# One decode step of a hybrid decoder on one core: cached sample values as the moving operand in column groups, and the prompt's softmax scaling on GpSimd

## The chip, the cores and the metric

The kernel runs on one core of a Trainium2 chip. The metric is device microseconds of one execution, median of several runs; smaller is better. The engines are named as in the profile: PE (TensorE matmul; PEld is its weight load), DVE (VectorE), ACT (ScalarE), POOL (GpSimd) and SP (SyncE, which issues the DMAs).

## What is computed

A two-layer decoder step for one prompt of 1024 tokens and 8 sample sequences of 4 new tokens each, all in fp32 (weights and activations of the large products are split into a high and a low part). Layer 0 mixes tokens with a convolution, layer 1 with dilated window attention of three branches (g = 0, 1, 2: dilation 1, 4, 16; four heads each). Only the attention matters here:

```python
# prompt: blocks of 128 queries against one or two blocks of 128 keys
s = jnp.einsum('nbqhd,nbkhd->nbhqk', qb, kk) * HEAD_DIM ** -0.5
logits = jnp.where(valid, s + bias, NEG_INF)
lse = jax.nn.logsumexp(logits, axis=-1)
p = jnp.exp(logits - lse[..., None])
o = jnp.einsum('nbhqk,nbkhd->nbqhd', p, vv)
# samples: 32 queries against 128 cached keys (and the new ones) of each branch
s = jnp.einsum('nthd,ntmhd->nhtm', q, kg) * (HEAD_DIM ** -0.5)
lse = jax.nn.logsumexp(where(valid, s + bias, NEG_INF), axis=-1)
o = jnp.einsum('nhtm,ntmhd->nthd', exp(logits - lse), vg)
# then both: softmax of the three branches' lse weighs the three o, and @ w_o
```

## The kernel before

The program is written out per engine, in order, with semaphores between engines. It runs layer 0, the query, key and value projections, `attention`, the output projection `wo`, and the FFN of layer 1. The large products take 128x128 weights and 352 moving columns (helper line L270).

The attention stage is one loop over n = 0 to 23 that every engine walks in its own order. n stands for u = n // 4 (branch u % 3, head pair j = u // 3) and q = n % 4, which names two blocks of 128 queries. A block of branch 0 has two blocks of keys (its first has one), every second one of branch 1 has two, and those of branch 2 have one. For each n:

- PE `scores(n)` (L1600) makes the logits in PSUM, two iterations ahead; DVE `logits(n)` (L1201) adds the bias, takes the maximum and writes SBUF, and L1206 negates the maximum; ACT `exps(n)` (L992) takes the exponential in place and its row sums.
- DVE `inverse_sums(n)` (L1223) inverts the sums, and DVE `normalise(n)` (L1216) multiplies the exponentials by them: four instructions of 128x128 or 128x256.
- PE `turn(n)` (L1615) transposes the result into PSUM; ACT and DVE copy half each to `pt` (`turned_away`, L611 and L612); PE `values(n)` (L1632) multiplies by V into two halves of 64 output partitions; DVE `values_away` (L1237, L1239) takes that out every second n.

DVE's order in iteration n is turned_away(n), inverse_sums(n+1), normalise(n+1), logits(n+2), and then values_away and the steps that weigh the branches. PE's is turn(n), scores(n+2), sample values, values(n). After values(14) PE runs `natural(0)` (L1641, L1645), and in n = 17 to 19 `spread` (L1659), whose results DVE multiplies in (`weigh`, L1277). At n = 21 DVE writes the low parts of the first head pair (L1282) and `samples_out` (L1288 to L1292).

The sample group's cached values come in 18 units of 512 KB (16 for branches 1 and 2, one sample each; 2 for branch 0, four samples each) through four slots `w_raw`. In iterations 1 to 18 PE's `sample_values` (L1672, L1677) multiplies one unit: for each token and head pair the 128x128 values are the loaded weights, and only the token's probabilities move, two columns (eight in branch 0):

```python
mm = e.matmul(bank[7][:, cc:cc + 2], w_raw[s][:, t * 256 + pr * P:t * 256 + pr * P + P],
              pc[:, cc:cc + 2], start=False, stop=(m == 17), skip_group_check=True)
```

`pc` is the transposed probabilities, copied from PSUM by DVE (L1312) ahead of the loop; `pn` (L1313) those of the new keys, which PE multiplies first (L1692). The trace records each fp32 product twice, so 8 products of `sample_values` stand as x16.

POOL splits weights (L252, L256: `put`) and is idle in the attention loop: its next task, the splits of `wo`, waits for the first three low parts that DVE writes at n = 21. SP refills a slot once PE has used it.

Of the kernel before, what the change touches and what calls it, by code (L numbers as in the profile page):

```python
# [100 lines left out]
def program(nc, ins, outs):  # L101
    with ExitStack() as ctx:
# [97 lines left out]
        vn = at("vn", [TSAM, 768], F, o_t + 1536)  # L200
        pc = at("pc", [P, 384], F, o_t + 4608)
        pn = at("pn", [TSAM, 384], F, o_t + 6144)
# [382 lines left out]

        handoff = sem("sample_handoff")
        key_in = [sem(f"key_in{i}") for i in range(3)]
        key_done, key_read = sem("key_done"), sem("key_read")
# [243 lines left out]
        def _(e):  # L832
# [51 lines left out]
            for k in (1, 2):  # L884
                for s in range(4):
                    put(e, "kv", s, k)
            e.wait_ge(at_["o_ready"], 3)
            for k in range(2):
# [299 lines left out]
        def dve_attention(e):  # L1188
# [19 lines left out]

            def normalise(n):
                u, q = n // 4, n % 4  # L1210
                e.wait_ge(at_["rs"], n + 1)
                for hp in range(2):
                    for i in range(2):
                        b = 2 * q + i
                        lo = 0 if PREV[u % 3][b] else P
                        last = e.tensor_scalar(lg[n % 4][:, hp, i, lo:256], lg[n % 4][:, hp, i, lo:256],  # L1216
                                               rsum[:, u, hp, b:b + 1], None, ALU.mult)
                last.then_inc(at_["norm"], 1)

            def inverse_sums(n):  # L1220
# [58 lines left out]
            def outputs_lo(j):  # L1279
                for gg in range(3):  # L1280
                    e.wait_ge(at_["hi"], 3 * j + gg + 1)
                    e.tensor_tensor(o_lo[:, 2 * gg + j, 0:TP], orows[j][gg][:, :], o_hi[:, 2 * gg + j, 0:TP].bitcast(F),  # L1282
                                    ALU.subtract).then_inc(at_["o_ready"], 1)

            def samples_out():
                e.wait_ge(att_used[1], 5)
# [291 lines left out]
        def pe_attention(e):  # L1578
# [83 lines left out]

            def sample_values(n):
                s, k = n % 4, n // 4
                e.wait_ge(landed[s], 16 * (n_land("att", s, k) + 1))
                m = n
                for pr in range(2):
                    if m < 16:
                        g, q0 = 1 + m // 8, TS_ * (m % 8)
                        for t in range(TS_):  # L1670
                            cc = ((2 * g + pr) * TSAM + q0 + t) * 2
                            mm = e.matmul(bank[7][:, cc:cc + 2], w_raw[s][:, t * 256 + pr * P:t * 256 + pr * P + P],  # L1672
                                          pc[:, cc:cc + 2], start=False, stop=(m == 17), skip_group_check=True)
                    else:
                        for nn in range(4):
                            cc = (pr * TSAM + TS_ * (4 * (m - 16) + nn)) * 2
                            mm = e.matmul(bank[7][:, cc:cc + 8], w_raw[s][:, nn * 256 + pr * P:nn * 256 + pr * P + P],  # L1677
                                          pc[:, cc:cc + 8], start=False, stop=(m == 17), skip_group_check=True)
                mm.then_inc(att_used[s], 1)

# [10 lines left out]
            for c in range(6):  # L1691
                e.matmul(bank[7][:, 64 * c:64 * c + 64], vn[:, P * c:P * c + P], pn[:, 64 * c:64 * c + 64],  # L1692
                         start=(c == 0), stop=False, skip_group_check=True)
            for n in range(NQ):
# [6 lines left out]
                if n == 15:  # L1701
                    e.wait_ge(at_["sub"], 1)
                if 1 <= n < 19:
                    sample_values(n - 1)
                values(n)
# [243 lines left out]
def cache_units(caches):  # L1949

    units = []
    for kv in range(2):
        for g in (1, 2):
            d = DIL[g]

            c = caches[g][:, :, kv].reshape(NS, P, d, 256)[:, :, 0:TS_]
            for n in range(NS):
# [101 lines left out]
```

## Time and profile before

| | before |
|---|---|
| median of 3 runs | 2727.31 us (2725.45 to 2729.66) |
| span of the profiled execution | 2733.5 us |
| PE, DVE, ACT, POOL busy over the span | 94%, 47%, 35%, 34% |
| mean granted clock of PE | 0.952 of full speed |
| chain that ended last | PE 80%, DVE 6%, no wait that the profile shows 4%, DMA 3%, POOL 2% |

The span runs from the first to the last instruction of the one execution that was profiled; no other time of that execution is given. A granted clock of 1.0 is 2.4 GHz and 0.5 is 1.2 GHz. An idle engine off the chain costs nothing, and a busy share over the whole span says little of the attention stage, which takes some 180 of the 2730 us.

### The profile page before, as it was taken

The page shows a single profiled execution, that of the slowest core. Times are in us where ns is not written, and L with a number is a line of the kernel's source. Part 1 is how long each engine was busy: PE and PEld are TensorE (multiplying, and loading weights), DVE is VectorE, ACT ScalarE, POOL GpSimd, SP SyncE. Part 2 cuts the span into 40 slices and gives each one's busy share as a digit, 9 for nine tenths or more (in the row PEclk, how much of TensorE's full clock was granted, in tenths as well). Part 3 has the DMA queues.
Part 4 walks back from the last instruction along what each step waited for, and adds up shares of the span by engine and source line. Part 5 has one row for each costly group of instructions (what it writes and reads, how often), then busy time and mean ns, then how long its engine had stood idle before and what let it go on. Part 6 is the DMA issues. An engine that isn't in the chain of part 4 may idle for free.

```text
span 2733.5 us, 40702 instructions
## 1 busy us (share of the span) xinstructions
PE 2562.5 (94%) x16264; PEld 2413.8 (88%) x16264; DVE 1283.7 (47%) x1534; ACT 963.7 (35%) x2198; POOL 923.9 (34%) x483
## 2 busy tenths in 40 slices
PE   5899989999999999999898987969999999999996
PEld 3777769999999999999898886869999999999996
DVE  3687775454443444444452015564643333333335
ACT  3312114344333343433443003323533333333334
POOL 1323315154444333444234210013544333433330
PEclk7999999999999999999999996679999999999998
DMA  7476641014444444312111425110111111111101
GB/s 275 155 210 191 195 146 32 1 69 158 158 158 158 158 158 146 132 70 101 53 39 62 155 78 187 61 63 16 61 49 44 46 46 46 46 46 46 40 29 70
DMA packets 90358, 270.09 MB, mean 99 GB/s; under 512 B 27664, under 2 KB 37584, under 8 KB 88432
## 3 DMA queue, kind: packets, MB, share of 16 engines
q1 hardware_dynamic: 90224, 268.11, 28.9%
q8 instruction: 108, 1.77, 0.3%
q14 instruction: 26, 0.21, 0.0%
HBM read 236.27 MB, written 58.67 MB: 108 GB/s over the span
## 4 chain that ended last, share of the span: by engine, by line
PE 80%; DVE 6%; issue 4%; DMA 3%; POOL 2%; ACT 2%; SPq 2%; POOLq 0%; DVEq 0%; ACTq 0%
PE bank L270 49%; PE bank L1521 17%; PE bank L289 2%; DMA w_raw<-in_ws 2%; PE bank L1672 1%; PE bank L1735 1%; PE bank L1600 1%; POOL w_lo L256 1%; PE bank L1615 1%; PE bank L312 1%; PE bank L1632 1%; PE bank L388 1%; SPq L658 1%; PE bank L375 1%; PE bank L1549 1%
## 5 line engine op out<-in xcount | busy, mean ns | idle before, releaser
L270 PE MATMUL bank<-h_hi,w_hi 128*128 128x352 f32 x2832 | 618.6, 326 | 10.9 <-issue 5.0
L270 PE MATMUL bank<-h_hi,w_lo 128*128 128x352 f32 x2832 | 612.1, 324 | 0.0
L270 PE MATMUL bank<-h_lo,w_hi 128*128 128x352 f32 x2832 | 611.2, 324 | 0.0
L256 POOL TENSOR_TENSOR w_lo<-w_raw,w_hi 128x1024 fp32r<-128x1024 f32 x182 | 487.5, 2680 | 132.9 <-ACT w_hi L1055 119.3
L270 PEld LDWEIGHTS bank<-h_hi,w_hi 128*128 128x128 f32 x2832 | 482.0, 190 | 37.7 <-issue 27.0
L1158 DVE SCALAR_TENSOR_TENSOR cv<-u,cwb,cv 128x1072 f32<-128x1072 f32 x88 | 153.7, 1746 | 752.6 <-ACT cv L926 752.6
L270 PEld LDWEIGHTS bank<-h_hi,w_lo 128*128 128x128 f32 x2832 | 487.9, 188 | 0.0
L270 PEld LDWEIGHTS bank<-h_lo,w_hi 128*128 128x128 f32 x2832 | 482.0, 188 | 0.0
L252 POOL CAST w_hi<-w_raw 128x1024 fp32r<-128x1024 f32 x168 | 203.4, 1211 | 823.9 <-DMA w_raw<-in_ws 380.4
L483 ACT ACTIVATE tb<-bank,mod 128x352 f32<-128x352 f32 x552 | 261.0, 544 | 249.8 <-PE bank L1521 171.0
L807 POOL TENSOR_TENSOR z_lo<-cv,z_hi 128x1024 fp32r<-128x1024 f32 x44 | 110.4, 2509 | 473.1 <-ACT z_hi L944 473.1
L493 DVE TENSOR_TENSOR x<-x,tb 128x1056 f32<-128x1056 f32 x192 | 252.1, 1313 | 6.8 <-DVE tb L492 0.3
L1521 PE MATMUL bank<-z_hi,w_hi 128*128 128x352 f32 x1056 | 229.0, 325 | 15.8 <-POOL z_lo L808 15.3
L913 ACT COPY u<-hist 128x16 f32 (+1 forms) x88 | 18.3, 208 | 632.4 <-PE bank L270 624.9
L1521 PE MATMUL bank<-z_hi,w_lo 128*128 128x352 f32 x1056 | 229.2, 326 | 0.0
L1521 PE MATMUL bank<-z_lo,w_hi 128*128 128x352 f32 x1056 | 228.4, 324 | 0.0
L1521 PEld LDWEIGHTS bank<-z_hi,w_hi 128*128 128x128 f32 x1056 | 179.9, 189 | 25.9 <-POOL z_lo L808 15.9
L492 DVE TENSOR_TENSOR tb<-tb,mod 128x32 f32<-128x32 f32 x192 | 102.3, 533 | 209.2 <-ACT tb L486 209.2
L1521 PEld LDWEIGHTS bank<-z_lo,w_hi 128*128 128x128 f32 x1056 | 181.9, 189 | 0.0
L1521 PEld LDWEIGHTS bank<-z_hi,w_lo 128*128 128x128 f32 x1056 | 180.2, 190 | 0.0
L1160 DVE SCALAR_TENSOR_TENSOR cv<-u,cwb,cv 128x1072 f32<-128x1072 f32 x88 | 136.6, 1552 | 11.9 <-DVE cv L1158 0.6
L926 ACT ACTIVATE cv<-u,cwb 128x1072 f32<-128x1072 f32 x88 | 113.0, 1285 | 14.3 <-ACT u L917 14.0
(240 smaller groups left out, 2730.5 us busy)
## 6 DMA issues: line engine op xcount, KB each, us to landing
w_raw<-in_ws SPq DMA_DIRECT2D x182, 512.0 KB, 5.6
w_mod<-in_wm SPq DMA_DIRECT2D x72, 512.0 KB, 5.9
out_kvs<-in_cache SPq DMA_DIRECT2D x8, 4088.0 KB, 19.9
w_modf<-in_wm SPq DMA_DIRECT2D x40, 512.0 KB, 4.3
shifts<-full SPq DMA_DIRECT2D x128, 129.5 KB, 2.5
kb<-in_att SPq DMA_DIRECT2D x18, 512.0 KB, 6.0
w_raw<-in_att SPq DMA_DIRECT2D x18, 512.0 KB, 3.6
x<-in_xt SPq DMA_DIRECT2D x8, 1056.0 KB, 11.1
```

The costliest lines, as they stand in the source:

```text
L252: e.tensor_copy(w_hi[s][:, :], w_raw[s][:, :]).then_inc(hi_done[s], 1)
L256: e.tensor_tensor(w_lo[s][:, :], w_raw[s][:, :], w_hi[s][:, :].bitcast(F), ALU.subtract).then_inc(split[s], 1)
L270: mm = e.matmul(bank[3 * b + c][:, 0:CW], w[s][:, kk * P:(kk + 1) * P], a[:, kk, c * CW:(c + 1) * CW], start=(kk == 0 and q == 0), stop=(k ...
L289: mm = e.matmul(bank[3 * s + c][:, 0:CW], w[s][:, kk * P:(kk + 1) * P], a[:, kk, c * CW:(c + 1) * CW], start=(kk == 0 and q == 0), stop=(k ...
L483: nc.scalar.activation(tbuf[:, c * CW:c * CW + w], bank[3 * b + c][:, 0:w], ACT.Identity, scale=gate0, **kw)
L492: ch(e.tensor_tensor(ts, ts, gates.unsqueeze(2).to_broadcast([P, NS, TS_]), ALU.mult))
L493: e.tensor_tensor(xm, xm, tbuf[:, :], ALU.add).then_inc(x_final, 1)
L807: e.tensor_tensor(z_lo[zi][:, 0:TP], cv[1][:, 0:TP], z_hi[zi][:, 0:TP].bitcast(F), ALU.subtract)
L926: nc.scalar.activation(cv[w][:, :], u[w][:, 0:UC], ACT.Identity, scale=cwb[:, cs, 0:1].rearrange("p o n -> p (o n)"), bias=cwb[:, cs, 3:4] ...
L1158: ch(e.scalar_tensor_tensor(cv[w][:, :], u[w][:, 1:1 + UC], cwb[:, cs, 1:2].rearrange("p o n -> p (o n)"), cv[w][:, :], ALU.mult, ALU.add))
L1160: e.scalar_tensor_tensor(cv[w][:, :], u[w][:, 2:2 + UC], cwb[:, cs, 2:3].rearrange("p o n -> p (o n)"), cv[w][:, :], ALU.mult, ALU.add).th ...
L1521: mm = e.matmul(bank[3 * b + c][:, 0:CW], w[s][:, m * P:(m + 1) * P], z[zi][:, c * CW:(c + 1) * CW], start=(zi == 0 and q == 0), stop=(zi ...
```

## The change

Two things change in the attention stage. First, the sample group's cached values become the moving operand. The probabilities are spread into zero-filled tiles `pcz` and `pcz0` (POOL clears them ahead of the loop, DVE copies the probabilities in), so that 32 columns of weights hold the rows of one sample's product and zeros elsewhere. The values move, 128 columns a product, into one of four groups of 32 output partitions. Units are taken in pairs, in iterations 1, 3, ... 17, and the host lays the units out so that the two of a pair belong to different groups. The result comes out as rows, so DVE copies it to `osr` at n = 18, PE transposes it at n = 19 (`sample_turn`), and `samples_out` reads that. The product with the new values (L1692) swaps its operands too. Second, `normalise` moves from DVE to POOL, ahead of POOL's `wo` splits.

```diff
-        pc = at("pc", [P, 384], F, o_t + 4608)
+        osr = at("osr", [P, 384], F, o_t + 4608)
+        pcz = at("pcz", [P, 8, 544], F, o_split)
+        pcz0 = at("pcz0", [P, 4, 160], F, o_split + 17408)
...
+            for s in (A0, A1, D0):
+                e.wait_ge(used[s], n_split("kv", s, 2) + 1)
+            e.memset(pcz[:, :, :], 0.0)
+            e.memset(pcz0[:, :, :], 0.0).then_inc(pcz_zero, 1)
+
+            def normalise(n):
+                u, q = n // 4, n % 4
+                e.wait_ge(at_["rs"], n + 1)
...
+                last.then_inc(at_["norm"], 1)
+
+            for n in range(NQ):
+                normalise(n)
             e.wait_ge(at_["o_ready"], 3)
...
+            def sample_rows():
+
+                e.wait_ge(att_used[1], 5)
+                e.tensor_copy(osr[:, :], bank[7][:, 0:384]).then_inc(osr_done, 1)
...
-            normalise(0)
             e.wait_ge(handoff, 6)
-            e.tensor_copy(pc[:, :], bank[4][:, 0:384])
+            e.wait_ge(pcz_zero, 1)
+            e.tensor_copy(pcz.rearrange("p k (m b) -> p k m b", b=34)[:, :, :, 0:2],
+                          bank[4][:, P:384].rearrange("p (k m h) -> p k m h", k=8, m=16))
+            e.tensor_copy(pcz0.rearrange("p k (n b) -> p k n b", b=40)[:, :, :, 0:8],
+                          bank[4][:, 0:P].rearrange("p (k n r) -> p k n r", k=4, n=4))
...
-                    normalise(n + 1)
...
+                if n == 18:
+                    sample_rows()
...
+            def sample_values(p):
...
+                for b in range(4):
+                    for i in range(2):
+                        s = (2 * p + i) % 4
+                        for pr in range(2):
+                            q = 32 * (2 * pr + i)
...
+                            mm = e.matmul(bank[7][q:q + 32, P * g:P * g + P], rows,
+                                          w_raw[s][:, 256 * b + P * pr:256 * b + P * pr + P],
+                                          start=False, stop=(g == 0 and b == 3), skip_group_check=True)
+                        if b == 3:
+                            mm.then_inc(att_used[s], 1)
...
+                if n % 2 == 1 and n < 18:
+                    sample_values(n // 2)
+                if n == 19:
+                    sample_turn()
```

On PE, this is the order of iteration 1 and the start of iteration 2 before: turn(1), scores(3), the first sample unit, values(1), turn(2).

```order
L1615 MATMUL bank<-ident,logits_132 128x128 x8
L1600 MATMUL bank<-kt,qt 128x256 x4
L1672 MATMUL bank<-pc,w_raw_60 128x2 x8
L1632 MATMUL bank<-pt_150,v_128 64x128 x8
L1615 MATMUL bank<-ident,logits_133 128x128 x8
```

And now:

```order
L1635 MATMUL bank<-ident,logits_132 128x128 x8
L1620 MATMUL bank<-kt,qt 128x256 x4
L1699 MATMUL bank<-w_raw_60,pcz 32x128 x2
L1699 MATMUL bank<-w_raw_61,pcz 32x128 x2
L1699 MATMUL bank<-w_raw_60,pcz 32x128 x2
L1699 MATMUL bank<-w_raw_61,pcz 32x128 x2
L1699 MATMUL bank<-w_raw_60,pcz 32x128 x2
L1699 MATMUL bank<-w_raw_61,pcz 32x128 x2
L1699 MATMUL bank<-w_raw_60,pcz 32x128 x2
L1699 MATMUL bank<-w_raw_61,pcz 32x128 x2
L1652 MATMUL bank<-pt_150,v_128 64x128 x8
L1635 MATMUL bank<-ident,logits_133 128x128 x8
```

Eight products that move two columns became sixteen that move 128, of two units, and iteration 2 has none.

On DVE, iteration 0 before: the copy of the turned exponentials, the inverse sums, the scaling, and the logits of n = 2.

```order
L611 COPY pt_149<-bank 128x384 [waits att_t_done]
L1223 RECIPROCAL rsum<-stat 128x2x2 [waits att_exp]
L1216 TENSOR_SCALAR logits_132<-logits_132,rsum 128x256 [waits att_rs]
L1216 TENSOR_SCALAR logits_132<-logits_132,rsum 128x256 x3
L1201 ISA logits_133,stat<-bank,btab 128x256 [waits att_s_done]
```

And now:

```order
L615 COPY pt_149<-bank 128x384 [waits att_t_done]
L1234 RECIPROCAL rsum<-stat 128x2x2 [waits att_exp]
L1223 ISA logits_133,stat<-bank,btab 128x256 [waits att_s_done]
```

The four scalings between the inverse sums and the next logits are gone from DVE. They stand on POOL, the last of them right ahead of the `wo` splits:

```order
L903 TENSOR_SCALAR logits_133<-logits_133,rsum 128x128 [waits att_rs]
L903 TENSOR_SCALAR logits_133<-logits_133,rsum 128x128 x3
L903 TENSOR_SCALAR logits_134<-logits_134,rsum 128x128 [waits att_rs]
L903 TENSOR_SCALAR logits_134<-logits_134,rsum 128x128 x3
L254 CAST w_hi_52<-w_raw_60 128x1024 [waits landed0,used0,att_o_ready]
L258 TENSOR_TENSOR w_lo_56<-w_raw_60,w_hi_52 128x1024 [waits hi_done0]
```

Before, the first of these `wo` splits was POOL's first instruction since the projections.

## Rows read from the trace of the kernel before

**Rows 1.** The page: the span.

```profile
span 2733.5 us, 40702 instructions
```

**Rows 2.** Chain that ended last, a fast iteration (n = 2): start us, us, piece.

```profile
1674.62 1.02 PE bank L1615 x8
...
1676.49 1.88 PE bank L1672 x16
1678.37 1.02 PE bank L1632 x16
1679.40 1.02 PE bank L1615 x8
```

**Rows 3.** The same chain, iteration 16 and the start of iteration 17.

```profile
1765.07 1.31 PE bank L1615 x6
...
1767.97 3.50 PE bank L1672 x16
...
1772.94 1.47 PE bank L1615 x6
```

**Rows 4.** Windows: stretch, us, busy of PE, PEld, DVE, ACT, POOL; clock, DMA, GB/s.

```profile
1672.00:1702.00 30.00, 30.00 (x265) 25.46 (x266) 20.69 (x94) 14.43 (x55) 0.00 (x0) 0.86 0.36 114
1702.00:1730.00 28.00, 28.00 (x150) 23.88 (x150) 12.24 (x64) 8.29 (x36) 0.00 (x0) 0.50 0.27 87
```

**Rows 5.** Timeline of DVE, one turn of its loop in branch 0.

```profile
1673.23 0.42 DVE L1201 CUSTOM_DVE_ANT_0 logits<-bank,btab 128x256 f32<-128x256 f32 x1
...
1677.04 0.18 DVE L1223 RECIPROCAL rsum<-stat 128x4 f32<-128x4 f32 x1 [0.67 <-ACT logits L992]
1677.26 1.14 DVE L1216 TENSOR_SCALAR logits<-logits,rsum 128x256 f32<-128x256 f32 x4
...
1678.31 0.28 DVE L1201 CUSTOM_DVE_ANT_0 logits<-bank,btab 128x128 f32<-128x128 f32 x1
```

**Rows 6.** The chain, cached keys (32 weight columns, 512 moving), twice six products.

```profile
1507.22 1.85 PE bank L1808 x12
...
1534.62 2.70 PE bank L1808 x12
```

**Rows 7.** Timeline of DVE and ACT in branch 2, first logits and last exponential.

```profile
1702.87 0.28 DVE L1201 CUSTOM_DVE_ANT_0 logits<-bank,btab 128x128 f32<-128x128 f32 x1
...
1705.50 0.18 ACT L992 ACTIVATION_READ_ACCUMULATOR logits<-logits,stat 128x1 f32 x1
```

**Rows 8.** The chain, natural(0).

```profile
1754.38 1.23 PE bank L1641 x8
1755.62 3.41 PE bank L1645 x16
```

**Rows 9.** The page's part 5, POOL: busy us, mean ns, idle.

```profile
L256 POOL TENSOR_TENSOR w_lo<-w_raw,w_hi 128x1024 fp32r<-128x1024 f32 x182 | 487.5, 2680 | 132.9 <-ACT w_hi L1055 119.3
...
L252 POOL CAST w_hi<-w_raw 128x1024 fp32r<-128x1024 f32 x168 | 203.4, 1211 | 823.9 <-DMA w_raw<-in_ws 380.4 <-DVE o_lo L1282 208.0 <-PE bank L270 207.4
```

**Rows 10.** Timeline of POOL and DVE late in the loop, n = 22.

```profile
1812.82 1.17 POOL L252 CAST w_hi<-w_raw 128x1024 fp32r<-128x1024 f32 x1
1813.12 0.42 DVE L612 COPY pt<-bank 128x256 f32<-128x256 f32 x1
```

**Rows 11.** Timeline of DVE late in the loop, n = 21 to 23.

```profile
1803.19 0.87 DVE L1216 TENSOR_SCALAR logits<-logits,rsum 128x128 f32<-128x128 f32 x4
...
1810.60 2.49 DVE L1292 TENSOR_TENSOR o_lo<-osam,o_hi 128x192 fp32r<-128x192 f32 x1
...
1813.66 3.85 DVE L1216 TENSOR_SCALAR logits<-logits,rsum 128x128 f32<-128x128 f32 x4
```

**Rows 12.** The chain ahead of the loop.

```profile
1659.83 1.01 DVE logits L1216 x4
...
1661.81 2.81 PE bank L1692 x12
```

**Rows 13.** The chain, sample values in iteration 18.

```profile
1783.20 1.88 PE bank L1677 x16
```

More of the change, by code:

```diff
@@ L586, in program @@
         handoff = sem("sample_handoff")
+        pcz_zero = sem("sample_weights_zero")
+        osr_done, osr_turned = sem("sample_rows_out"), sem("sample_rows_turned")
         key_in = [sem(f"key_in{i}") for i in range(3)]
@@ L886, in _ @@
                     put(e, "kv", s, k)
+            for s in (A0, A1, D0):
[5 more added lines that the diff above has]
+                e.wait_ge(at_["rs"], n + 1)
+                for hp in range(2):
+                    for i in range(2):
+                        b = 2 * q + i
+                        lo = 0 if PREV[u % 3][b] else P
+                        last = e.tensor_scalar(lg[n % 4][:, hp, i, lo:256], lg[n % 4][:, hp, i, lo:256],
+                                               rsum[:, u, hp, b:b + 1], None, ALU.mult)
+                last.then_inc(at_["norm"], 1)
+            for n in range(NQ):
+                normalise(n)
             e.wait_ge(at_["o_ready"], 3)
@@ L1207, in logits @@
                                 ALU.mult).then_inc(at_["nm"], 1)
[L1209 to L1218, printed above, removed]
             def inverse_sums(n):
@@ L1283, in outputs_lo @@
                                     ALU.subtract).then_inc(at_["o_ready"], 1)
+            def sample_rows():
+                e.wait_ge(att_used[1], 5)
+                e.tensor_copy(osr[:, :], bank[7][:, 0:384]).then_inc(osr_done, 1)
             def samples_out():
-                e.wait_ge(att_used[1], 5)
+                e.wait_ge(osr_turned, 1)
                 ov = bank[7][:, 0:384].rearrange("p (c t h) -> p c t h", c=6, h=2)
@@ L1661, in spread @@
                 mm.then_inc(at_["t_done"], 1)
[L1663 to L1679, printed above, removed]
+            def sample_values(p):
+                for i in range(2):
+                    n = 2 * p + i
+                    e.wait_ge(landed[n % 4], 16 * (n_land("att", n % 4, n // 4) + 1))
+                g = 1 + p // 4 if p < 8 else 0
+                for b in range(4):
+                    for i in range(2):
+                        s = (2 * p + i) % 4
+                        for pr in range(2):
+                            q = 32 * (2 * pr + i)
+                            if g:
+                                r0 = 32 * (4 * (p % 4) + b)
+                                rows = pcz[:, 4 * (g - 1) + 2 * pr + i, r0:r0 + 32]
+                            else:
+                                rows = pcz0[:, 2 * pr + i, 32 * b:32 * b + 32]
+                            mm = e.matmul(bank[7][q:q + 32, P * g:P * g + P], rows,
[3 more added lines that the diff above has]
+                            mm.then_inc(att_used[s], 1)
@@ L1681, in pe_attention, with sample_turn @@
+            def sample_turn():
+                e.wait_ge(osr_done, 1)
+                for g in range(3):
+                    mm = e.transpose(bank[7][:, P * g:P * g + P], osr[:, P * g:P * g + P], eye)
+                mm.then_inc(osr_turned, 1)
             scores(0)
@@ L1691, in pe_attention @@
             for c in range(6):
-                e.matmul(bank[7][:, 64 * c:64 * c + 64], vn[:, P * c:P * c + P], pn[:, 64 * c:64 * c + 64],
-                         start=(c == 0), stop=False, skip_group_check=True)
+                g, r = c // 2, 64 * (c % 2)
+                e.matmul(bank[7][r:r + 64, P * g:P * g + P], pn[:, 64 * c:64 * c + 64], vn[:, P * c:P * c + P],
+                         start=(g == 0), stop=False, skip_group_check=True)
             for n in range(NQ):
@@ L1702, in pe_attention @@
                     e.wait_ge(at_["sub"], 1)
-                if 1 <= n < 19:
-                    sample_values(n - 1)
+                if n % 2 == 1 and n < 18:
+                    sample_values(n // 2)
+                if n == 19:
+                    sample_turn()
                 values(n)
@@ L1956, in cache_units @@
             c = caches[g][:, :, kv].reshape(NS, P, d, 256)[:, :, 0:TS_]
-            for n in range(NS):
+            for n in range(NS) if kv == 0 else (0, 4, 1, 5, 2, 6, 3, 7):
                 if kv == 0:
```

## The prediction

> **What bounds the kernel now.** I read the page first: the span is 2733.5 us [rows 1], and PE is busy for nearly all of it, so a gain must come out of PE's path or out of what PE waits for. The runs' median is 2727.3 us; the profiled execution is 6.2 us (0.2%) longer, and no other time of it is given. A saving of some 50 us scales by 0.998 between the two, so I take it off the median. A measurement of this kernel can tell 0.2%, about 5.5 us, from no change.
>
> Then the chain that ended last, in the attention stage. It is PE, piece after piece. A fast iteration goes from turn(2) at 1674.62 to turn(3) at 1679.40, 4.78 us, and 1.88 of them are the sample unit [rows 2]. A late one, n = 16, takes 7.87 us with 3.50 in the sample unit [rows 3]. The pieces are the same work at two clocks: the windows show a granted clock of 0.86 (a mixture of 2.4 and 1.2 GHz) in 1672 to 1702 us and 0.50 (1.2 GHz throughout) in 1702 to 1730 us [rows 4]. From turn(2) to turn(16) the loop takes 90.45 us [rows 2, 3], 6.46 per iteration.
>
> A chain shows one path only, so I looked in the timeline for a second one just under it. DVE and ACT form a ring: logits(n+1) on DVE, its exponentials on ACT, inverse sums and scaling on DVE, then logits(n+2). One turn of it in branch 0 goes from 1673.23 to 1678.31, 5.08 us [rows 5]: as long as PE's 4.78. **Both** have to shrink, and the change cuts both: the sample unit on PE, the scaling in the ring.
>
> **Sample values on PE.** The old unit is bounded by its weight loads: 1.88 us for eight products that move two columns. A new pair has sixteen products with 32 weight columns and 128 moving ones, spread over four groups of output partitions. Do groups run beside each other? Cached keys have that form, with 512 columns: six products took 1.85 us where they fall into four groups and 2.70 us where they fall into two [rows 6]. With two groups the records queue six deep, with four groups four deep, 2.70/6 = 0.45 and 1.85/4 = 0.46 each: so groups do overlap, and the depth of the queue sets the time. The new pair has 32 records, eight deep. values(2) has 16 records of 128 columns on two groups, also eight deep, and takes 1.02 us [rows 2]; that is the nearest row and my price, twice that at 1.2 GHz. A pair replaces two units: 1.02 for 3.76 us at full clock, 2.04 for 7.0 at half. If groups did not overlap, 32 records at 1.02/8 = 0.13 us would make 4.1 us, and that is the other end.
>
> **The ring.** Without the scaling, 1677.26 to 1678.31 [rows 5], it is 5.08 - 1.05 = 4.03 us in branch 0. In branch 2, where all forms are 128 wide, logits begin at 1702.87 and the last exponential ends at 1705.68 [rows 7]; with 0.22 us for the inverse sums (1677.04 to 1677.26) that makes 3.03. Branch 1 has half of either form: 3.53 as their mean. PE beside it, at full clock: 4.78 - 1.88 + half a pair, 0.51, is 3.41 us in branch 0 and less in the others. So the ring becomes the bound. From turn(2) to turn(16) there are six iterations of branch 0, four of branch 1, four of branch 2: 24.2 + 14.1 + 12.1 = 50.4, and natural(0), for which the ring stops, 4.64 [rows 8]: 55.1 in place of 90.45, **35.4 less**.
>
> That asks for full clock. At half clock throughout, an iteration costs what n = 16 costs without its unit, 4.37, and half a pair, 1.02: 5.39, and the stretch 14 x 5.39 + 4.6 = 80.1. Granted 0.86 means 28% of the time at 1.2 GHz. There the two-column products took 1.88 of 4.78 us; in the stretch at 0.50 they took about half of every iteration. They go, and wide products come for them, so I choose half of that share, 14%: 0.14 x (80.1 - 55.1) = **3.5 back**; 0 and 7.0 are the ends.
>
> **The scaling on POOL.** POOL did nothing here, and no row has its TENSOR_SCALAR. The nearest are the CAST, one input, 1.21 us for 1024 columns, and the TENSOR_TENSOR, two inputs, 2.68 us [rows 9]: an estimate by columns gives 0.30 to 0.67 us for 256, 1.2 to 2.7 for the four of an iteration. One input makes the CAST the nearer, with a fixed part I cannot see: 0.40, 1.6 in all. This is not in the ring but beside it: inverse sums, scaling, turn (1.02 us), copy by DVE (0.42 for 256 columns [rows 10], so some 0.7) must end before the next inverse sums, 4.03 later. That leaves about 2.0 us. At 1.6 it costs nothing, covered by the exponentials of the next n; at 2.7 it adds 0.7 to iterations of branch 0 and less to the others, about 6 us in all.
>
> Does POOL disturb DVE? Yes, for some forms: late in the loop, while POOL split weights, four scalings took 3.85 us against 0.87 at 1803, and L1292 took 2.49 [rows 11]. A copy out of PSUM beside a CAST kept its 0.42 [rows 10]. In the new loop DVE runs PSUM-sourced logits and copies beside POOL; only the negated maximum (L1206) reads and writes SBUF. By the rows for PSUM sources it loses nothing, and I add nothing. The Trainium skill (SBUF — State Buffer, Who interferes with whom) says that GpSimd and a VectorE instruction in a two-port mode, or with two SBUF inputs, exclude each other for the whole instruction. By that rule, with the rows agreeing on the slow forms, the negation would wait out one scaling in every turn of the ring; that is the second rival.
>
> **The rest.** Ahead of the loop the new-value product, 2.81 us at half clock [rows 12], now runs in two groups: 1.4 less; DVE loses a scaling of 1.01 there and gains a second copy. I take **2** (1 to 4). The clearing of `pcz` by POOL comes after its last projection split, while PE still has a projection and the values' turns to do: hidden; uncovered it would delay the loop by some 6 us (4992 columns by the CAST). Iteration 16: 7.87 to 3.5, **4.3**. In iterations 17 to 19 PE and DVE alternate on `spread`, so that PE's pieces count in full: 18 loses 1.88 [rows 13], 17 loses 1.88 - 1.02, 19 gains three transposes, 0.4: **2.3**. The copy to `osr` falls while PE turns and scores. At n = 21 to 23 the `wo` splits now come after the last scaling: L1292 falls from 2.49 to about 0.5, and 3.85 us of scaling become about 1.0 on POOL, **4.9**. What is late next is `wo`: its first split ends 1.21 + 2.68 = 3.9 us after POOL's last scaling, while PE has turn(23), values(23) and natural(1), another 4.6 us: covered. SP refills pairs two iterations ahead or more, at a DMA share of 0.36 [rows 4]: hidden.
>
> Sum: 35.4 - 3.5 + 2 + 4.3 + 2.3 + 4.9 = 45.4, so 2727.3 - 45.4 = **2682 us**.
>
> **The rivals.**
> 1. PE stays the bound, because the clock stays at 1.2 GHz or the groups do not overlap. For it: the clock was 0.50 for 28 us. Against: [rows 6], and those 28 us held the two-column products. At half clock the stretch saves 10.4, n = 16 2.5, the rest some 7: 20, **2707 us**. Without overlap an iteration is 2.90 + 2.05, the stretch 78 with the clock's 3.5, and 17 to 19 gain nothing: 25, **2702 us**.
> 2. POOL lengthens the ring: scalings at 0.67 us (6 us), or a negation held until a scaling of 0.40 ends, in some 16 turns (6.4 us), or both: **2688 to 2694 us**.
> 3. Slower: POOL becomes the bound. It needs over 6.46 us for an iteration's four scalings, 1.6 each. For it: beside each other a DVE scaling took 3.85/0.87 = 4.4 times as long; were POOL the side that waits, 0.40 would become 1.8 and an iteration 7.0 to 8.0. At 8.0 the 24 iterations cost some 34 more and the tail gives 5 back: **2756 us**. Against: DVE's instructions here are short, and most read PSUM.
> 4. Nothing changes, because another wait (the units' DMAs) holds the loop: 2727 us. The DMA share speaks against it.
>
> **How the numbers follow.** Forecast 0.62, rival 1 0.16, rival 2 0.17, rival 3 0.03, rival 4 0.02. The low end: full clock throughout (3.5), the start at 4 (2 more), and both natural stretches at full clock (half of 4.64 each): 56 in all, with a little for `spread`: 2670. The high end takes in rival 2 and the case without overlap, up to 2704. Faster has forecast and rivals 1 and 2, 0.95; same 0.02; slower 0.03.
>
> **What would show it.** Right: a pair of about 1.0 us in the chain; turn(n) to turn(n+1) near 4.0, 3.5, 3.0 us in branches 0, 1, 2; the granted clock over 0.9 from 1672 us until natural(0); PE waiting for POOL's scaling or for the copies; L1292 near 0.5 us. Wrong: pairs of 2 us and a clock of 0.50 (rival 1); POOL scalings over 0.5 us each, or an L1206 of several tenths (rival 2); POOL busy without gaps (rival 3).

## The result and the profile after

The change made the kernel faster, by less than half of what was forecast. Before took 2728.5 us (median of 4 runs beside it), the changed kernel 2709.1 us (4 runs, 2698.4 to 2712.1): a ratio of 0.9913, 95% interval 0.9884 to 0.9942. The forecast was 2682 us, its range 2670 to 2704. The profiled execution took 2711.3 us.

The page, against [rows 1], has a span 24.0 us shorter, and one line to which no row of before was shown, the queue that fetches instructions:

```profile
span 2709.5 us, 40724 instructions
...
q8 instruction: 144, 2.36, 0.4%
```

The line has packets, MB and share. In the kernel before it has 108 packets:

```profile
q8 instruction: 108, 1.77, 0.3%
```

I come back to it.

The chain that ended last (start us, us, piece) in branch 0, against [rows 2]:

```profile
1671.57 1.10 PE bank L1635 x8
1672.68 0.02 issue
1672.70 0.69 DVE pt L615
1673.39 0.10 DVE rsum L1234
1673.49 0.08 issue
1673.57 3.64 POOL logits L903 x4
1677.21 0.04 issue
1677.26 1.11 PE bank L1635 x8
```

From turn(1) to turn(2) it takes 5.68 us. Before, this chain was PE alone; now it goes round turn, DVE's copy, DVE's inverse sums and POOL's four scalings, and no sample pair is in it. The groups by line and form (instructions, busy us, mean ns, idle before) give POOL's price:

```profile
L903 POOL TENSOR_SCALAR logits<-logits,rsum 128x256 f32<-128x256 f32 x44 | 40.3, 926 | 12.6 <-DVE rsum L1234 12.6
L903 POOL TENSOR_SCALAR logits<-logits,rsum 128x128 f32<-128x128 f32 x52 | 30.9, 605 | 79.3 <-DVE rsum L1234 79.3
```

0.93 us for 256 columns, where the prediction took 0.40 and allowed at most 0.67 from [rows 9]. What PE waited for from 1664 to 1800 us (total us, times, longest) has one large entry:

```profile
PE bank L1635 <- POOL logits L903: 24.3, 16, 2.7
```

The windows of [rows 4] show PE idle for a quarter to a third of the time and the clock a mixture of its two levels (columns as there; the third stretch is turn(2) to turn(16)):

```profile
1672.00:1702.00 30.00, 22.44 (x269) 16.41 (x266) 15.31 (x69) 13.95 (x54) 17.76 (x23) 0.89 0.32 115
1702.00:1730.00 28.00, 19.29 (x228) 14.04 (x228) 14.45 (x69) 13.32 (x58) 17.13 (x26) 0.88 0.35 124
1677.30:1747.30 70.00, 53.36 (x619) 39.73 (x619) 36.50 (x168) 34.69 (x130) 41.84 (x56) 0.88 0.30 107
```

The chain later, n = 16 and 17, with the last sample pair (L1699) and, behind `values`, the first `spread` (L1679):

```profile
1747.26 0.89 PE bank L1635 x6
...
1751.99 0.87 PE bank L1635 x6
1752.86 0.86 PE bank L1620 x8
1753.72 1.01 PE bank L1699 x32
1754.73 0.81 PE bank L1652 x12
1755.53 1.77 PE bank L1679 x32
```

A pair takes 1.01 us at full clock: the column groups do run beside each other, and that price was right. Iteration 16, from the start of turn(16) at 1747.26 to that of turn(17) at 1751.99, takes 4.73 us ([rows 3]: 7.87).

Late in the loop DVE (timeline; answers the middle row of [rows 11]) is no longer held up:

```profile
1782.45 0.36 DVE L1308 TENSOR_TENSOR o_lo<-osam,o_hi 128x192 fp32r<-128x192 f32 x1
```

**Where the time went.** The attention stage starts when the last key arrives, at a time that differs between runs whatever the kernel: first scores at 1649.19 before, 1651.81 after (timeline of PE, idle before):

```profile
1649.19 3.36 PE L1600 MATMUL bank<-kt,qt 64*128 64x128 f32 x16 [14.91 <-DMA kt<-out_kt]
```

```profile
1651.81 1.66 PE L1620 MATMUL bank<-kt,qt 64*128 64x128 f32 x8 [16.06 <-DMA kt<-out_kt]
```

Over all the profiles here it lies between 1641.5 and 1651.8. So I count from the first scores: 1084.3 us to the end before, 1057.7 after, 26.6 less. The medians differ by 19.4 only. Of the 7.2 us between the two, 2.6 are the later first scores, and 4.6 lie in which executions were profiled: the span of the one before is 5.0 us above the median of its runs, that of the one after 0.4. By stretch, from the starts of the pieces in the traces:

| stretch | before | after | change | forecast |
|---|---|---|---|---|
| first scores to turn(2) | 25.4 | 25.5 | +0.1 | -2 |
| turn(2) to turn(16) | 90.5 | 70.0 | -20.5 | -31.9 |
| turn(16) to turn(17) | 7.9 | 4.7 | -3.2 | -4.3 |
| turn(17) to turn(20) | 25.3 | 18.4 | -6.9 | -2.3 |
| turn(20) to the first `wo` product | 28.2 | 25.3 | -2.9 | -4.9 |
| `wo` to the last PE sum | 885.6 | 890.7 | +5.1 | 0 |
| last PE sum to the end | 21.6 | 23.1 | +1.5 | 0 |

Counted in this way two rows make most of the miss: 11.4 us in the loop, and 5.1 us in a stretch that the change does not touch. In it, the second feed-forward loop (counted from the pair of products ahead of it to the last PE sum) takes 792.2 us instead of 787.0. The loop runs five times; one run through it is called a trip. The PE timeline has a hole of 0.7 to 1.1 us at the end of each of the first four trips, and none there before. One of them, in the brackets of the second line (idle us, what ended it):

```profile
2223.54 0.65 PE L272 MATMUL bank<-h_hi,w_lo 128*128 128x352 f32 x3
2225.33 0.74 PE L272 MATMUL bank<-h_hi,w_hi 128*128 128x352 f32 x3 [1.14 <-issue]
```

From 2150 to 2500 us, inside that loop, the queue of instructions moved 21 packets, and none in the kernel before:

```profile
q8 instruction: 21, 0.34, 0.4%
```

### The profile page after: what moved, and what is told of

Read it like the earlier page. It is cut to its first block, busy times and chain, and to the rows that moved or that the text cites. A ratio compares the mean times of both kernels' runs of the same rounds, so it can differ in the third digit from the quotient of the medians.

```text
span 2709.5 us, 40724 instructions
## 1 busy us (share of the span) xinstructions
PE 2517.7 (93%) x16267; PEld 2368.7 (87%) x16267; DVE 1265.3 (47%) x1440; ACT 963.8 (36%) x2198; POOL 993.5 (37%) x581
## 3 DMA queue, kind: packets, MB, share of 16 engines
q8 instruction: 144, 2.36, 0.4%
## 4 chain that ended last, share of the span: by engine, by line
PE 77%; DVE 7%; issue 5%; DMA 4%; POOL 4%; SPq 2%; ACT 2%; POOLq 0%; DVEq 0%; ACTq 0%
PE bank L272 49%; PE bank L1541 17%; DMA w_raw<-in_ws 2%; POOL logits L903 2%; PE bank L291 2%; SPq L662 1%; PE bank L1769 1%; DMA out_cap<-full 1%; DVE ada L451 1%; POOL w_lo L258 1%; PE bank L390 1%; PE bank L314 1%; PE bank L377 1%; PE bank L1635 1%; PE bank L1569 1%
## 5 line engine op out<-in xcount | busy, mean ns | idle before, releaser
L258 POOL TENSOR_TENSOR w_lo<-w_raw,w_hi 128x1024 fp32r<-128x1024 f32 x182 | 484.5, 2663 | 136.6 <-ACT w_hi L1077 123.1
L935 ACT COPY u<-hist 128x16 f32 (+1 forms) x88 | 18.4, 209 | 635.8 <-PE bank L272 628.3
L1541 PEld LDWEIGHTS bank<-z_hi,w_hi 128*128 128x128 f32 x1056 | 180.6, 189 | 24.6 <-POOL z_lo L812 15.9
```

The costliest lines, as they stand in the source:

```text
L258: e.tensor_tensor(w_lo[s][:, :], w_raw[s][:, :], w_hi[s][:, :].bitcast(F), ALU.subtract).then_inc(split[s], 1)
L1541: mm = e.matmul(bank[3 * b + c][:, 0:CW], w[s][:, m * P:(m + 1) * P], z[zi][:, c * CW:(c + 1) * CW], start=(zi == 0 and q == 0), stop=(zi ...
```

## The experiments

Theory A: POOL's scaling price closes a loop over DVE's copy and inverse sums, and that loop, not DVE's ring, sets the pace. Rivals: B, that the gain comes mostly from taking the scaling off DVE; C, that POOL's own work or PE and its clock set the pace. Theory L: PE's code ahead of the second feed-forward loop grew by 14 instructions (the trace has three weight loads, three multiplications and eight semaphore instructions more), which decides whether that loop stays loaded. Its rival is D, other engines' code or plain spread. Each ratio is to the kernel before, on the same chip. "The loop" is the attention loop from turn(2) to turn(16); the table below the runs has the stretches. Where two kernels have the same attention code, their loops differ by up to 1.7 us (70.0 and 68.3 in the changed kernel and e5), so a smaller difference is not read.

**e1: scaling back on DVE.**

```diff
-            for n in range(NQ):
-                normalise(n)
             e.wait_ge(at_["o_ready"], 3)
...
                     inverse_sums(n + 1)
+                    normalise(n + 1)
```

> The changed kernel with the scaling back on DVE at its old place (after the inverse sums), the sample units as changed. Theory A (POOL's scaling at 0.93/0.61 us closes a loop inverse sums, scaling, turn, copy of 5.68 us, and that is as long as the old ring of 5.08 and more): the attention loop is no slower without POOL, turn(2) to turn(16) 63 to 71 us against 70.0 of the changed kernel and 90.5 before, branch 0 iterations near 5.1; the end of the loop loses 3 to 6 us because the wo splits run beside DVE's scaling again; in all 2700 to 2718 us. Rival B (moving the scaling off DVE is what most of the gain comes from): most of the gain is lost, 2720 us or more. Theory L (11 more PE instructions ahead of the second feed-forward loop shift its code so that it is fetched again in every trip): this kernel has the changed kernel's PE program, so instruction fetches go on through that loop and it takes 5 to 7 us more than before.

2700.0 us, ratio 0.9892 (0.9864 to 0.9920). The sample units alone gain as much as the whole change or more: the loop is 65.8 us against 70.0. B falls. The price is at the end, where turn(20) to turn(23) takes 19.4 us instead of 15.5, DVE's scaling and the low part being slow again beside the `wo` splits (DVE's timeline):

```profile
1761.60 0.87 DVE L1225 TENSOR_SCALAR logits<-logits,rsum 128x128 f32<-128x128 f32 x4
...
1769.00 2.48 DVE L1306 TENSOR_TENSOR o_lo<-osam,o_hi 128x192 fp32r<-128x192 f32 x1
1772.06 3.86 DVE L1225 TENSOR_SCALAR logits<-logits,rsum 128x128 f32<-128x128 f32 x4
```

**e2: scaling to POOL, sample units as before.** In the kernel before:

```diff
+            for n in range(NQ):
+                normalise(n)
             e.wait_ge(at_["o_ready"], 3)
...
                     inverse_sums(n + 1)
-                    normalise(n + 1)
```

> The kernel before with only the scaling moved to POOL, sample units as before. Theory A: PE's pieces with the old units (4.78 us at full clock, 6.46 in the mean) lie near or over the POOL loop's 5.68, so nothing is gained in the loop: turn(2) to turn(16) 88 to 98 us against 90.5, the end of the loop 3 to 5 us shorter, in all 2720 to 2735 us. Rival B: 2712 us or less. Theory L: PE's program is that of the kernel before, so no instruction fetches within the second feed-forward loop after its first trip, and that loop takes as long as before.

2739.4 us, ratio 1.0028 (1.0012 to 1.0045): slower, a little above the expected 2735. The loop took 97.0 us against 90.5, the end gave 3.5 back. By itself this half of the change costs time. The second feed-forward loop, with PE's program of before, was not fetched again (108 packets).

**e3: inverse sums first.**

```diff
-                turned_away(n)
                 if n + 1 < NQ:
                     inverse_sums(n + 1)
+                turned_away(n)
```

> The changed kernel with DVE's inverse sums of n+1 put ahead of its copy of n, so that POOL's scaling need not wait for PE's turn and the copy. Theory A: the closed loop opens; the path is copy, logits, exponentials, inverse sums, scaling, turn over two iterations, about 4.5 us each: turn(2) to turn(16) 60 to 66 us against 70.0, in all 2699 to 2705 us (5 to 8 less than the changed kernel in the same stretch). Rival C (POOL's own work or PE's clock sets the pace): the stretch stays at 68 to 72 us. Theory L: instruction fetches through the second feed-forward loop as in the changed kernel.

2697.7 us, ratio 0.9882 (0.9853 to 0.9910), a microsecond better than expected; the loop 65.7 us. Only the order on DVE differs from the changed kernel; POOL's price is the same (0.93 us for 256 columns). So POOL's work alone (C) does not set the pace, the closed loop does.

**e4: scaling shared.** POOL takes the first head of a pair, DVE the second.

```diff
-                for hp in range(2):
+                for hp in range(1):
...
-                e.wait_ge(at_["norm"], n + 1)
+                e.wait_ge(at_["norm"], 2 * n + 2)
```

> The changed kernel with the scaling shared out: the first head of a pair on POOL, the second on DVE, at the same places. Theory A: POOL's part is 1.86 us instead of 3.64 in branch 0, the closed loop 3.9 us, the ring 4.03 + 0.5 = 4.55; turn(2) to turn(16) 59 to 65 us, in all 2697 to 2705 us. Rival C: stays at 68 to 72 us. If DVE and POOL hold each other up when both scale in SBUF (as late in the loop of the kernel before), DVE's two scalings take well over 0.27 us each. Theory L: instruction fetches through the second feed-forward loop as in the changed kernel.

2695.2 us, ratio 0.9870 (0.9841 to 0.9898), 2 us better than expected; the loop 62.1 us. The two engines do hold each other up a little: in the mean DVE's scaling took 0.46 us for 256 columns (0.35 in the kernel before) and POOL's 0.96 (0.93 in the changed kernel), by the groups of either engine, the last line being that of the kernel before:

```profile
L903 POOL TENSOR_SCALAR logits<-logits,rsum 128x256 f32<-128x256 f32 x22 | 21.1, 962 | 19.1 <-DVE rsum L1245 19.1
...
L1238 DVE TENSOR_SCALAR logits<-logits,rsum 128x256 f32<-128x256 f32 x22 | 9.6, 460 | 0.2
```

```profile
L1216 DVE TENSOR_SCALAR logits<-logits,rsum 128x256 f32<-128x256 f32 x44 | 13.8, 349 | 0.2
```

**e5 and e6: the place of PE's code.** Fill-in products (`keep_busy`: identity by identity) stand ahead of the query stage: e5 takes 7 out of the changed kernel (the diff), e6 puts 7 into the kernel before (18 to 25). The traces record each of these fp32 products twice, so that they have 28 PE instructions fewer or more where the expectations say 14. By the traces' count the loop stands 14 instructions earlier in e5 than in the kernel before, 14 later in the changed kernel, and 28 later in e6.

```diff
-            keep_busy(e, 18)
+            keep_busy(e, 11)
             pe_sum(e, 4, acc, (sq_added, 32))
```

> The changed kernel with 7 of the 18 fill-in products left out ahead of the sum at the start of the query stage: 14 PE instructions fewer, so that PE's second feed-forward loop stands where it stands in the kernel before. Theory L (the place of the code decides whether the loop is fetched once or in every trip): instruction-queue packets fall from 144 to about 108, none in the second feed-forward loop after its first trip, no PE gaps of 1.0 to 1.5 us at its trips, and its stretch is 787 to 790 us instead of 792; in all some 5 us less than the changed kernel. Rival D (the fetches come from other engines' longer programs, or the 5 us are spread between runs): fetches and stretch as in the changed kernel.

> The kernel before with 25 fill-in products in place of 18 at the same place: 14 PE instructions more, the second feed-forward loop stands where it stands in the changed kernel. Theory L: about 144 instruction packets, gaps of 1.0 to 1.5 us at four trips of that loop, its stretch 792 to 793 us instead of 787; slower than before by 4 to 7 us. Rival D: 108 packets, as before.

e5: 2701.7 us, ratio 0.9893 (0.9874 to 0.9912). Its page has

```profile
q8 instruction: 108, 1.77, 0.3%
```

no holes at the trips, and the second feed-forward loop takes 787.8 us. e6: 2736.4 us, ratio 1.0023 (1.0006 to 1.0040): the kernel before, made slower by seven idle products. Its page and PE timeline:

```profile
q8 instruction: 144, 2.36, 0.4%
```

```profile
2245.71 0.65 PE L270 MATMUL bank<-h_hi,w_lo 128*128 128x352 f32 x3
2247.51 0.74 PE L270 MATMUL bank<-h_hi,w_hi 128*128 128x352 f32 x3 [1.16 <-issue]
```

and the second feed-forward loop takes 792.5 us. Theory L holds in both directions, and D falls: in all fifteen profiles that loop takes 786.9 to 789.4 us with 108 packets and 792.0 to 793.0 with 144. Which of the two it is follows the place by PE's program, whatever the other engines' programs hold: 108 at the two earlier places, 144 at the two later ones.

**e7: e4 and e5 together.**

> The scaling shared between POOL and DVE, and the 7 fill-in products left out. If the two effects are separate, they add: 2695 less 5, 2687 to 2693 us; attention from turn(2) to the first output product 108 to 110 us, second feed-forward loop 787 to 790 us.

2692.5 us, ratio 0.9859 (0.9838 to 0.9881), loop 62.9 us, second feed-forward loop 786.9 us, all as expected: the two effects add.

**e8: POOL's scaling made short.** Only 48 columns of each row are scaled, the rest stay unscaled.

```diff
-                        last = e.tensor_scalar(lg[n % 4][:, hp, i, lo:256], lg[n % 4][:, hp, i, lo:256],
+                        last = e.tensor_scalar(lg[n % 4][:, hp, i, 208:256], lg[n % 4][:, hp, i, 208:256],
```

> The changed kernel with POOL's scaling cut to the last 48 of the 128 or 256 columns of each instruction; the other columns are left unscaled. By the two forms of the changed kernel (926 and 605 ns) an instruction of 48 columns should take about 0.40 us, the price that the prediction took. If only that price was wrong in the loop, the prediction's other terms hold: iterations of 4.0, 3.5 and 3.0 us in the three branches, turn(2) to turn(16) 55 to 60 us, in all about 2690 us (the layout of the second feed-forward loop is as in the changed kernel). If the sample pairs, the clock or DVE's ring were mis-sized as well, the stretch stays over 62 us.

POOL's scaling among the groups by line:

```profile
L903 POOL TENSOR_SCALAR logits<-logits,rsum 128x48 f32<-128x48 f32 x96 | 36.6, 404 | 107.9 <-DVE rsum L1234 107.9
```

At the price that the prediction took, 0.40 us, the loop takes 58.1 us, and the prediction's sum for it was 55.1 + 3.5 = 58.6. The granted clock from 1672 to 1702 us is 1.00. 2691.0 us, ratio 0.9844 (0.9821 to 0.9866), with the second feed-forward loop still at 792.6. The other terms of the loop were right in sum.

**e9: a constant in place of the inverse sum.** The probabilities stay unscaled.

```diff
-                                               rsum[:, u, hp, b:b + 1], None, ALU.mult)
+                                               1.0, None, ALU.mult)
```

> The changed kernel with POOL's scaling by the constant 1.0 in place of the row's inverse sum (the probabilities stay unscaled). It tells what in the instruction is slow. By the three sizes seen (404, 605, 926 ns at 48, 128, 256 columns) the price is 284 ns and 2.51 ns per column. Theory E (the operand read from SBUF makes it slow): with a constant the instruction goes at the CAST's rate, 1.0 ns per column, 0.4 to 0.55 us for 256 columns, and turn(2) to turn(16) falls to 57 to 62 us. Theory F (any TENSOR_SCALAR on POOL has this rate): 0.9 us, stretch 68 to 72 us.

The same groups:

```profile
L903 POOL TENSOR_SCALAR logits<-logits 128x256 f32<-128x256 f32 x44 | 36.8, 850 | 12.9 <-DVE rsum L1234 12.9
L903 POOL TENSOR_SCALAR logits<-logits 128x128 f32<-128x128 f32 x52 | 26.7, 530 | 80.1 <-DVE rsum L1234 80.1
```

The operand costs 75 ns; the 2.5 ns per column stay. That is F for the rate. The loop took 64.3 us, less than F's 68 to 72, since four times 75 ns come off each of its iterations (14 x 0.3 = 4.2); the last 1.5 us are within the spread. 2698.4 us, ratio 0.9894 (0.9864 to 0.9924).

**e10: the same scaling as products of two tensors.**

```diff
+                los = [0 if PREV[u % 3][2 * q + i] else P for i in range(2)]
+                if los[0] == los[1]:
+                    v = lg[n % 4][:, :, :, los[0]:256]
+                    last = e.tensor_tensor(v, v, rsum[:, u, :, 2 * q:2 * q + 2].unsqueeze(3)
+                                           .to_broadcast([P, 2, 2, 256 - los[0]]), ALU.mult)
...
```

> The changed kernel with POOL's four scalings written as one or two products of two tensors, the second being the inverse sums repeated along the row. The split of weights, a TENSOR_TENSOR of 1024 columns, took 2.48 us (2.42 ns per column): four times 256 columns in one should take about 2.6 us instead of 3.64, four times 128 1.4 instead of 2.36. Theory A: the closed loop shortens by 1.0 us per iteration to 4.6 in branch 0: turn(2) to turn(16) 58 to 63 us, in all about 7 to 10 us less than the changed kernel in that stretch. If the repeated operand is read slower, the instruction takes 3.6 us or more and nothing is gained.

The same groups, now of two lines:

```profile
L902 POOL TENSOR_TENSOR logits<-logits,rsum 128x1024 f32<-128x1024 f32 x6 | 11.4, 1896 | 17.9 <-DVE rsum L1238 17.9
...
L902 POOL TENSOR_TENSOR logits<-logits,rsum 128x512 f32<-128x512 f32 x8 | 8.3, 1042 | 25.9 <-DVE rsum L1238 25.9
L907 POOL TENSOR_TENSOR logits<-logits,rsum 128x256 f32<-128x256 f32 x10 | 6.2, 615 | 64.7 <-DVE rsum L1238 64.7
```

1.90 us in place of 3.64 for the same 1024 columns, under the expected 2.6. That is inside the 2.0 us that the prediction found room for, and the loop takes 57.5 us, just under the expected 58 to 63. 2687.8 us, ratio 0.9860 (0.9828 to 0.9891).

**e11: e1 and e5 together.**

> The scaling back on DVE, as in the first of these kernels, and the 7 fill-in products left out: what the sample units alone are worth with the second feed-forward loop placed as before. Theories A and L together: 5 us less than the 2700 measured with the loop refetched, 2691 to 2698 us, second feed-forward loop 787 to 790 us, turn(2) to turn(16) 64 to 68 us.

2699.0 us, ratio 0.9898 (0.9871 to 0.9926), a microsecond above what was expected. Both loops are as expected (65.0 and 788.3 us), but the median is only 1 us under e1's, not 5; counted from the first scores, it is 1049.7 us to the end against 1052.3 of e1.

**e12: e10, e3 and e5 together.**

> Scaling on POOL as products, inverse sums ahead of the copy, and the 7 fill-in products left out. Theory A: with both shorter the ring (4.0, 3.5, 3.0 us) bounds the loop nearly alone: turn(2) to turn(16) 56 to 62 us, second feed-forward loop 787 to 790 us, in all 2682 to 2692 us, the best so far or level with the shared scaling (2692.5).

2685.2 us, ratio 0.9849 (0.9822 to 0.9877), loop 59.5 us: the fastest median, its interval clear of 1 and of the changed kernel's (0.9884 to 0.9942). With the products, e3's order gains nothing more.

**e13: e10 and e5 together**, just the two causes undone.

> The changed kernel with just the two causes undone that the earlier runs point to: the scaling as products (POOL 1.9 us per iteration instead of 3.64) and the second feed-forward loop placed as before. If these two account for the whole of what the prediction missed, the span from the first scores of the attention to the end falls from 1057.7 us to 1035 to 1038, 46 to 49 less than the 1084.3 before (the prediction's sum says 45.4 less), and the median lies at 2680 to 2686 us. If something else is missing in the sum, it stays over 1040 us and the median over 2688.

2686.7 us, ratio 0.9852 (0.9821 to 0.9882), 0.7 us above the expected median; from the first scores to the end 1035.1 us, as expected. Stretches in us:

| kernel | scores to end | turn(2) to turn(16) | turn(20) to `wo` | second feed-forward loop |
|---|---|---|---|---|
| before | 1084.3 | 90.5 | 28.2 | 787.0 |
| changed | 1057.7 | 70.0 | 25.3 | 792.2 |
| e1 scaling on DVE | 1052.3 | 65.8 | 28.2 | 792.8 |
| e2 scaling on POOL alone | 1091.6 | 97.0 | 24.7 | 789.4 |
| e3 sums first | 1051.3 | 65.7 | 24.3 | 792.0 |
| e4 shared | 1047.5 | 62.1 | 24.2 | 793.0 |
| e5 fewer | 1053.0 | 68.3 | 25.4 | 787.8 |
| e6 before, more | 1090.0 | 90.5 | 28.5 | 792.5 |
| e7 shared, fewer | 1040.0 | 62.9 | 23.9 | 786.9 |
| e8 short | 1041.8 | 58.1 | 24.6 | 792.6 |
| e9 constant | 1051.5 | 64.3 | 24.5 | 792.1 |
| e10 products | 1040.7 | 57.5 | 23.5 | 792.6 |
| e11 scaling on DVE, fewer | 1049.7 | 65.0 | 28.6 | 788.3 |
| e12 products, sums first, fewer | 1036.2 | 59.5 | 23.5 | 787.2 |
| e13 both | 1035.1 | 59.1 | 23.5 | 786.9 |

## Why the prediction missed

Its sign was right, its size wrong, and the time fell outside the range. The step that failed is **"The scaling on POOL"**, the term "0.40, 1.6 in all ... At 1.6 it costs nothing", with its bounds of 0.30 to 0.67 us per instruction. Measured: 0.93, 3.64 in all for 256 columns.

- **The path was right.** The prediction said that inverse sums, scaling, turn and copy must end before the next inverse sums, 4.03 us later, which "leaves about 2.0 us". 3.64 is 1.64 over, and 4.03 + 1.64 = 5.67; the chain shows 5.68. Worked through with the chain's pieces (scaling, turn, copy and 0.26 us between them) the three branches take 5.68, 4.71 and 3.71 us, and six, four and four of them with natural(0) at full clock (0.99 + 1.79 in the chain) make 70.5, where 70.0 was measured. That the two are so near is in part luck: branch 2 took 16.7 us for 14.8, and the four late iterations of branch 0 with natural(0) 22.2 for 25.5. Of the loop's terms the price was the one that was wrong, and e8 and e10 show it from the other side: with four scalings in 1.6 us (e8) or the same in 1.90 (e10) the stretch takes 58.1 and 57.5 against the 58.6 of the sum.
- **The price had no bound.** The two rows taken as ends were other operations. The TENSOR_TENSOR's 0.67 for 256 columns came near the 0.615 of e10, but in part by luck, since that product has another price per column and a fixed part. TENSOR_SCALAR lies outside both: its three sizes (404, 605, 926 ns) lie on one line of 0.28 us and 2.51 ns per column, against the CAST's 1.0 to 1.2 ns. "One input makes the CAST the nearer" was the choice that failed.
- **Sample values on PE**: right. 1.01 us a pair for 1.02; groups overlap, rival 1 falls. In 1672 to 1702 the clock was 0.89, not over 0.9. PE now waited there, and in e8 and e10, with a shorter scaling, it was 1.00; but e4, with a shorter loop too, had 0.89, so that the wait is the reason is not shown.
- **The ring and the clock**: right where nothing else binds. In e8 the eleven iterations from turn(2) to turn(13) take 39.3 us, 38.3 by the prediction's 4.03, 3.53 and 3.03; the last three with natural(0) take 18.8 for 16.7. The 3.5 us set aside for the clock cover both in size, not in kind: the granted clock was 1.00 through those eleven iterations, and in the last three (0.82) the chain holds two loads of ACT's function tables, 1.28 us each, which the prediction has nowhere. In the changed kernel the ring lies hidden behind the POOL loop.
- **The rest.** Iteration 16 gave 3.2 of 4.3, because the POOL loop holds it too (e8: 4.6). Iterations 17 to 19 gave 6.9 for 2.3: `spread` took 1.77 us each time (1.77, 3.39 and 2.87 before), which the prediction left out of its sum. The end gave 2.9 of 4.9: L1308 fell to 0.36 us, but POOL's price counts here too (2.36 us an iteration in the chain; with products, in e10, the end gives 4.7), and the first `wo` product starts 9.8 us after turn(23) instead of 8.8. One us of that is DVE's step after the last copy (L1257): in both kernels it ends 0.07 us after the POOL split that it overlaps, which is 1.94 us after its start now and 0.87 before. The start gave nothing, because its iterations too wait for POOL (e10: 2.2 for 2).
- **What no step held**: the second feed-forward loop, 5.2 us. All terms of the sum lie in the attention stage, and so what follows it was put at nothing without a reason; that PE's program is 14 instructions longer, and what that does in a later stage, was not looked at.
- **Rival 2** had the scaling's price as its condition, but its 0.67 us and 6 us in all were too small; its other half, the negation of the maximum held by POOL, took 0.218 us in the changed kernel against 0.170 before. With products it is larger: 0.376 us, 0.2 more per turn of the ring in the mean. One of them in e10 starts at 1673.02 while a product runs, and ends 0.02 us after it (timeline below); all that are held in e10 end within 0.03 us of the product's end. This agrees with the rule of the Trainium skill (SBUF — State Buffer, Who interferes with whom) that the prediction weighed; the loop reached the forecast all the same. Beside the TENSOR_SCALAR of the changed kernel the agreement is only in part: a negation at 1670.67 took 0.42 us, though the scaling beside it went on until 0.85 us after that start, and one at 1680.63, in the middle of another scaling, took its usual 0.17. The groups by line, of the kernel before, the changed kernel and e10, then the timeline of e10:

```profile
L1206 DVE TENSOR_SCALAR stat<-stat 128x4 f32<-128x4 f32 x24 | 4.1, 170 | 0.8
```

```profile
L1228 DVE TENSOR_SCALAR stat<-stat 128x4 f32<-128x4 f32 x24 | 5.2, 218 | 0.8
```

```profile
L1232 DVE TENSOR_SCALAR stat<-stat 128x4 f32<-128x4 f32 x24 | 9.0, 376 | 0.8
```

```profile
1671.90 1.90 POOL L902 TENSOR_TENSOR logits<-logits,rsum 128x1024 f32<-128x1024 f32 x1 [2.43 <-DVE rsum L1238]
...
1673.02 0.80 DVE L1232 TENSOR_SCALAR stat<-stat 128x4 f32<-128x4 f32 x1
```

With the price brought inside the 2.0 us and the code back in a place where it is not refetched (e13), the span from the first scores is 49.2 us shorter than before, where the sum said 45.4. Stretch by stretch, in the order of the first table, e13 gives 2.2, 31.4, 4.6, 6.8 and 4.7 us, where the sum had 2, 31.9, 4.3, 2.3 and 4.9: all but `spread` come out within half a microsecond. By medians the gain is 39.5 us (2726.2 to 2686.7), and by the interval of the ratio 32 to 49. So the two causes account for the miss within what a measurement can tell.

The 1.5 us at the very end of the changed kernel are the clock: its last 18 sums on PE take 3.66 us at a granted clock of 0.55, and 2.17 at 1.00 in the kernel before. Kernels of either layout have them (e5 and e11 do, e7 and e13 do not); why the clock differs there stays open. So does what makes the first scores move by up to 10 us between executions.

## What to carry to other kernels

Before work goes to an idle engine, work out the price at which it stops being free, here 2.0 us per iteration, and see whether any row shows that very operation on that engine; a different operation there bounds nothing, and the same arithmetic in another form (a product with a repeated operand) can cost half. A chain over three engines may take the place of the path that was cut: look where the moved step now stands in the other engines' order, since an order can give back part of a price (e3: 65.7 us for 70.0). And where a long loop follows, compare the instruction packets before and after: here 14 instructions more ahead of it were paid for in every trip.

## What was not expected of the hardware

- POOL's TENSOR_SCALAR in fp32 costs 0.28 us and 2.51 ns per column, 75 ns of it for a multiplier read from SBUF; TENSOR_TENSOR with a repeated second operand took 0.615, 1.04 and 1.90 us for 256, 512 and 1024 columns, 1.67 ns per column, less than the 2.48 us of a split that reads two whole tensors of 1024 (L258 in e10, mean from 1660 to 1840 us).
- PE's second feed-forward loop is fetched again in every trip after its first, at some 1.2 us of PE's time (a trip takes 140.8 us for 139.6), or not at all, by a shift of 14 instructions in the code ahead of it. The Trainium skill (Advanced Engine Details and Errata, ISA Cache) gives blocks of 16 KB, 256 instructions, and 128 KB on TensorE. The packets agree with the block (2.36 MB in 144 is 16.4 KB each). The trace has 1756 PE instructions in a trip (864 weight loads, 864 multiplications and 28 others). By the page's block that is an estimated 6.9 blocks, so that the loop's place would decide whether it lies in seven or eight of them. Which blocks the chip kept, no run here shows.
